# Merge stage with token chunks outside and weight slices inside, and its up-projections from rounded parts

## The diff under test

The loops of the merge stage change places: the chunk is outside and the slice inside, so step i = 8c + m, and each slice is loaded and split three times. The up-projections are made like the gates: the branch outputs and the up-weights are split into a rounded part and a rest (`mixed_hi`, `mixed_lo` once per chunk; `wy_hi`, `wy_lo` once per step), and three float32r products replace one float32 product. TensorE signals the gates (`mg_g`) apart from the end of the step (`mg_mm`). ScalarE and VectorE run the 24 steps written out, not in a loop. The first three blocks of w_o are loaded later, after two chunks, into the place of `oswT`. Some semaphores of a later stage are shared; nothing else of that stage changes.

```diff
+            for i in range(2, 3 * KD):
+                sp.wait_ge(s["mg_mm"], i - 1)
+                lift_in(i % KD, i % 2)
+                if i == 2 * KD + 1:
+                    for k in range(3):
+                        sp.dma_start(wo_raw[k], quarters(A["w_o"][:, k * D:(k + 1) * D])).then_inc(s["wo_in0"], 16)
...
-            def weights_hi(n, slot, count, free=True):
-                act.wait_ge(s[f"lw_in{slot}"], count)
-                if free:
-                    act.wait_ge(s["mg_mm"], n)
-                nc.scalar.copy(z_hi[slot], z_raw[slot]).then_inc(s["w_hi"], 1)
-            weights_hi(0, 0, 32, free=False)
+            def weights_hi(i):
+                act.wait_ge(s[f"lw_in{i % 2}"], 32 * (i // 2 + 1))
+                nc.scalar.copy(z_hi[i % 2], z_raw[i % 2]).then_inc(s["w_hi"], 1)
+                if i >= 2:
+                    act.wait_ge(s["mg_mm"], i - 1)
+                nc.scalar.copy(wy_hi[i % 2], wy[i % 2]).then_inc(s["w_hi"], 1)
+            def mixed_hi(c):
+                c0, w0 = MC[c]
+                for j in range(2):
+                    nc.scalar.copy(o_hi[c][j], o_raw[j][:, :, c0:c0 + w0]).then_inc(s["ot_hi"], 1)
+            weights_hi(0)
             rg(11)
-            def merge(m2_, slot, split=True):
-                for c in range(3):
-                    g = 3 * (2 * m2_ + slot) + c
-                    q = (3 * slot + c) % 2
-                    bz = lift[4 * q:]
-                    act.wait_ge(s["mg_mm"], g + 1)
-                    for j in range(2):
-                        nc.scalar.activation(g2b[:, q, j, 0:MC[c][1]], bz[j][:, 0:MC[c][1]], ACT.Sigmoid).then_inc(s["mg_s"], 1)
-                    if c == 0 and split:
-                        weights_hi(g, 1 - slot, 32 * (m2_ + 1 + slot))
-            with act.Fori(0, KD // 2 - 1) as m2_:
-                merge(m2_, 0)
-                merge(m2_, 1)
-            merge(KD // 2 - 1, 0)
-            merge(KD // 2 - 1, 1, split=False)
+            act.wait_ge(s["rg_r"], 12)
+            mixed_hi(0)
+            for i in range(3 * KD):
+                c, m = divmod(i, KD)
+                bz = lift[4 * (i % 2):]
+                act.wait_ge(s["mg_g"], i + 1)
+                for j in range(2):
+                    nc.scalar.activation(g2b[:, i % 2, j, 0:MC[c][1]], bz[j][:, 0:MC[c][1]], ACT.Sigmoid).then_inc(s["mg_s"], 1)
+                if i + 1 < 3 * KD:
+                    weights_hi(i + 1)
+                if m == 1 and c < 2:
+                    mixed_hi(c + 1)
...
-            def weights_lo(m, slot):
-                dve.wait_ge(s["w_hi"], m + 1)
-                nc.vector.tensor_tensor(z_lo[slot], z_raw[slot], z_hi[slot], ALU.subtract).then_inc(s["w_lo"], 1)
-            weights_lo(0, 0)
+            def weights_lo(i):
+                dve.wait_ge(s["w_hi"], 2 * i + 1)
+                nc.vector.tensor_tensor(z_lo[i % 2], z_raw[i % 2], z_hi[i % 2], ALU.subtract).then_inc(s["w_lo"], 1)
+                dve.wait_ge(s["w_hi"], 2 * i + 2)
+                nc.vector.tensor_tensor(wy_lo[i % 2], wy[i % 2], wy_hi[i % 2], ALU.subtract).then_inc(s["w_lo"], 1)
+            def mixed_lo(c):
+                c0, w0 = MC[c]
+                for j in range(2):
+                    dve.wait_ge(s["ot_hi"], 2 * c + j + 1)
+                    nc.vector.tensor_tensor(o_lo[j][:, :, c0:c0 + w0], o_raw[j][:, :, c0:c0 + w0], o_hi[c][j], ALU.subtract
+                                            ).then_inc(s["ot_lo"], 1)
+            weights_lo(0)
             rg(11)
-            def merge(m, slot, split=True):
-                for c in range(3):
-                    g = 3 * m + c
-                    q = (3 * slot + c) % 2
-                    by = lift[4 * q:]
-                    if c == 1 and split:
-                        weights_lo(m + 1, 1 - slot)
-                    dve.wait_ge(s["mg_s"], 2 * g + 2)
-                    for j in range(2):
-                        w0 = MC[c][1]
-                        link(nc.vector.tensor_tensor(g2b[:, q, 2 + j, 0:w0], by[2 + j][:, 0:w0], g2b[:, q, j, 0:w0], ALU.mult))
-                    n = w0 // P
-                    a, b = (g2b[:, q, 2 + j, 0:n * P].rearrange("p (t c) -> p t c", t=n) for j in range(2))
-                    last = nc.vector.tensor_tensor(mT[:, 3 * c:3 * c + n, bass.ds(m, 1), :].rearrange("p t o c -> p t (o c)"),
-                                                   a, b, ALU.add)
-                    if c == 2:
-                        last = nc.vector.tensor_tensor(mTs[:, bass.ds(m, 1), :], g2b[:, q, 2:3, n * P:w0],
-                                                       g2b[:, q, 3:4, n * P:w0], ALU.add)
-                    last.then_inc(s["mg_r"], 1)
-            with dve.Fori(0, KD // 2 - 1) as m2_:
-                link.loop(m2_, 12)
-                merge(2 * m2_, 0)
-                merge(2 * m2_ + 1, 1)
-            link.end(KD // 2 - 1)
-            merge(KD - 2, 0)
-            merge(KD - 1, 1, split=False)
+            mixed_lo(0)
+            for i in range(3 * KD):
+                c, m = divmod(i, KD)
+                q, w0 = i % 2, MC[c][1]
+                by = lift[4 * q:]
+                if i + 1 < 3 * KD:
+                    weights_lo(i + 1)
+                if m == 1 and c < 2:
+                    mixed_lo(c + 1)
+                dve.wait_ge(s["mg_s"], 2 * i + 2)
+                dve.wait_ge(s["mg_mm"], i + 1)
+                for j in range(2):
+                    link(nc.vector.tensor_tensor(g2b[:, q, 2 + j, 0:w0], by[2 + j][:, 0:w0], g2b[:, q, j, 0:w0], ALU.mult))
+                n = w0 // P
+                a, b = (g2b[:, q, 2 + j, 0:n * P].rearrange("p (t c) -> p t c", t=n) for j in range(2))
+                last = nc.vector.tensor_tensor(mT[:, 3 * c:3 * c + n, m, :], a, b, ALU.add)
+                if c == 2:
+                    last = nc.vector.tensor_tensor(mTs[:, m, :], g2b[:, q, 2, n * P:w0], g2b[:, q, 3, n * P:w0], ALU.add)
+                last.then_inc(s["mg_r"], 1)
...
-            def merge(m2_, slot, free):
-                pe.wait_ge(s["w_lo"], 2 * m2_ + slot + 1)
-                for c in range(3):
-                    g = 3 * (2 * m2_ + slot) + c
-                    if free or 3 * slot + c >= 2:
-                        pe.wait_ge(s["mg_r"], g - 1)
-                    elif c == 0:
-                        pe.wait_ge(s["rg_r"], 12)
-                    bs = lift[4 * ((3 * slot + c) % 2):]
-                    c0, w0 = MC[c]
-                    cols = slice(c0, c0 + w0)
-                    for j in range(2):
-                        for k in range(KD):
-                            wc = slice((KD * j + k) * P, (KD * j + k + 1) * P)
-                            for n, (w, x) in enumerate(((z_hi, hT_hi[k]), (z_hi, hT_lo[k]), (z_lo, hT_hi[k]))):
-                                mm(bs[j][:, 0:w0], w[slot][:, wc], x[:, cols], start=k == 0 and n == 0,
-                                   stop=k == KD - 1 and n == 2)
-                    for j, src in enumerate((oretT, oswT)):
-                        for k in range(H):
-                            last = mm(bs[2 + j][:, 0:w0], wy[slot][:, (4 * j + k) * P:(4 * j + k + 1) * P], src[:, k, cols],
-                                      start=k == 0, stop=k == H - 1)
-                    last.then_inc(s["mg_mm"], 1)
-            merge(0, 0, False)
-            merge(0, 1, False)
+            def merge(c, m2_, slot):
+                i = KD * c + 2 * m2_ + slot
+                pe.wait_ge(s["w_lo"], 2 * i + 1)
+                if not isinstance(i, int) or i >= 2:
+                    pe.wait_ge(s["mg_r"], i - 1)
+                elif i == 0:
+                    pe.wait_ge(s["rg_r"], 12)
+                bs = lift[4 * slot:]
+                c0, w0 = MC[c]
+                cols = slice(c0, c0 + w0)
+                for j in range(2):
+                    for k in range(KD):
+                        wc = slice((KD * j + k) * P, (KD * j + k + 1) * P)
+                        for n, (w, x) in enumerate(((z_hi, hT_hi[k]), (z_hi, hT_lo[k]), (z_lo, hT_hi[k]))):
+                            last = mm(bs[j][:, 0:w0], w[slot][:, wc], x[:, cols], start=k == 0 and n == 0,
+                                      stop=k == KD - 1 and n == 2)
+                last.then_inc(s["mg_g"], 1)
+                pe.wait_ge(s["w_lo"], 2 * i + 2)
+                for j in range(2):
+                    pe.wait_ge(s["ot_lo"], 2 * c + j + 1)
+                    for k in range(H):
+                        wc = slice((H * j + k) * P, (H * j + k + 1) * P)
+                        for n, (w, x) in enumerate(((wy_hi, o_hi[c][j][:, k]), (wy_hi, o_lo[j][:, k, cols]),
+                                                    (wy_lo, o_hi[c][j][:, k]))):
+                            last = mm(bs[2 + j][:, 0:w0], w[slot][:, wc], x, start=k == 0 and n == 0,
+                                      stop=k == H - 1 and n == 2)
+                last.then_inc(s["mg_mm"], 1)
+            merge(0, 0, 0)
+            merge(0, 0, 1)
```

(67 more changed lines are left out.)

## What the kernel has to compute

```python
za, zb = h @ w_in[:, za_cols], h @ w_in[:, zb_cols]      # 1032x1024 @ 1024x1024 each
y_ret = (o_ret * silu(rg)) @ w_up_ret                    # 1032x512  @ 512x1024
y_swa = o_swa @ w_up_swa                                 # 1032x512  @ 512x1024
merged = sigmoid(za) * y_ret + sigmoid(zb) * y_swa
x = x + g1 * (merged @ w_o)                              # the next stage
```

## Where the time went without the edit

| | before |
|---|---|
| time, median of 3 (range) | 1347.52 us (1339.08 to 1347.98) |
| span of the profiled execution | 1342.7 us |
| TensorE busy, whole span | 1217.0 us (91%) |
| VectorE, ScalarE busy | 750.3 us (56%), 509.1 us (38%) |
| merge stage, 512 to 804 us: TensorE busy | 292.00 of 292.00 us |
| merge stage: VectorE, ScalarE busy | 52.05 us, 31.30 us |
| merge stage: granted TensorE clock, DMA rate | 1.00, 43 GB/s |
| idle of TensorE just before the stage's first products | 2.0 us, until VectorE's last retention gating (L1295) |
| load of one 1 MB gate slice, issue to landing | 5.0 us |

### Its profile

The page is one execution under the profiler, slowest core; times in us unless marked ns, Lnnn a source line. Parts: engine busy times, 40 slices in busy tenths (PEclk is TensorE's granted clock), DMA queues, the critical chain, the costliest instruction groups (busy, mean ns, idle before and its releaser), DMA issues.

```text
span 1342.7 us, 18152 instructions
## 1 busy us (share of the span) xinstructions
PE 1217.0 (91%) x6849; PEld 937.8 (70%) x6849; DVE 750.3 (56%) x1437; ACT 509.1 (38%) x862; POOL 152.3 (11%) x169
## 2 busy tenths in 40 slices
PE   4789999999998999999999998998499999998965
PEld 1777677676775798888888886886367766665632
DVE  1865656665667342221122216447599988888937
ACT  2733323333233221111011103112188887777732
POOL 1300000000000000000000001110122233324301
PEclk9899999999998999999999998999599999999978
DMA  9542221422222032111111004234699999999754
GB/s 355 214 165 90 84 102 69 151 86 88 87 83 84 38 129 94 48 47 48 47 47 47 0 5 185 79 124 174 227 326 374 364 370 356 359 364 365 272 224 174
DMA packets 53662, 219.75 MB, mean 164 GB/s; under 512 B 7960, under 2 KB 15712, under 8 KB 45018
## 3 DMA queue, kind: packets, MB, share of 16 engines
q1 hardware_dynamic: 45138, 197.25, 39.8%
q0 software_dynamic: 7536, 18.42, 4.1%
q10 hardware_dynamic: 928, 3.28, 0.6%
HBM read 202.03 MB, written 24.72 MB: 169 GB/s over the span
## 4 chain that ended last, share of the span: by engine, by line
PE 73%; DVE 10%; DMA 10%; issue 3%; ACT 3%; SPq 1%; POOL 0%; POOLq 0%; DVEq 0%; ACTq 0%
PE p L1722 13%; PE p L1959 10%; PE p L2067 10%; DMA G<-in_we 7%; PE p L1963 6%; PE psS L1986 4%; PE psS L2086 4%; PE p L1895 3%; PE psS L1959 3%; PE p L1986 3%; PE psS L1963 2%; DMA D<-in_w_qkv 1%; PE p L1800 1%; PE psS L1773 1%; DVE E L1091 1%
## 5 line engine op out<-in xcount | busy, mean ns | idle before, releaser
L1722 PE MATMUL p<-A 128*128 128x512 f32 (+3 forms) x1080 | 258.0, 386 | 10.2 <-DVE A L1102 10.2
L1722 PEld LDWEIGHTS p<-A 128*128 128x128 f32 (+1 forms) x1080 | 174.5, 182 | 62.3 <-issue 12.7
L2067 PE MATMUL p<-C 128*96 128x512 f32 x768 | 195.5, 407 | 16.3 <-DVE C L1607 16.3
L2067 PEld LDWEIGHTS p<-C 128*96 128x96 f32 x768 | 123.4, 166 | 73.0 <-issue 26.0
L1497 DVE TENSOR_TENSOR C<-G,C 128x2048 fp32r<-128x2048 f32 x64 | 146.2, 2284 | 24.6 <-ACT C L961 24.6
L1362 DVE TENSOR_TENSOR work<-p,work 128x384 f32<-128x384 f32 (+1 forms) x36 | 18.6, 516 | 238.0 <-ACT work L892 237.6
L1959 PE MATMUL p<-A,B 128*128 128x384 f32 (+1 forms) x864 | 142.7, 323 | 2.0 <-DVE M L1295 2.0
L1959 PEld LDWEIGHTS p<-A,B 128*128 128x128 f32 x864 | 137.0, 188 | 4.5 <-issue 2.2
L961 ACT CAST C<-G 128x2048 fp32r<-128x2048 f32 x62 | 118.7, 1915 | 21.1 <-DMA G<-in_we 13.9
L2086 PE MATMUL psS<-C 128*96 128x512 f32 x384 | 97.3, 402 | 2.0 <-DVE C L1619 2.0
L1963 PE MATMUL p<-M 128*128 128x384 f32 (+1 forms) x288 | 87.2, 452 | 0.0
(11 more groups left out here) (284 smaller groups left out, 1766.8 us busy)
## 6 DMA issues: line engine op xcount, KB each, us to landing
G<-in_we SPq DMA_DIRECT2D x96, 1024.0 KB, 19.6
M<-in_w_ada SPq DMA_DIRECT2D x8, 2048.0 KB, 8.1
M<-in_x SPq DMA_DIRECT2D x18, 512.0 KB, 4.9
M<-in_rope SPq DMA_DIRECT2D x45, 192.0 KB, 2.4
D<-in_w_qkv SPq DMA_DIRECT2D x4, 2048.0 KB, 10.5
F<-in_lift SPq DMA_DIRECT2D x8, 1024.0 KB, 5.0
M<-y_dram SPq DMA_DIRECT2D x8, 1024.0 KB, 11.9
M<-in_w_ada SPq DMA_DIRECT2D x8, 768.0 KB, 9.9
```

The source lines that it names most:

```text
L1722: last = mm(out, x[k][:, t0:t0 + rows], y(k), start=k == 0 and j == 0, stop=k == KD - 1 and j == 2)
L2067: last = mm(up_bank[slot][0:CAP, :], x[:, k, :], kcols(w, k), start=k == 0 and j == 0, stop=k == KD - 1 and j == 2)
```

## Timing with the edit

Slower: a run takes 1.6% more time than it did.

| | before | after |
|---|---|---|
| time, median (range), 4 runs each | 1347.75 us (1339.08 to 1349.73) | 1368.31 us (1367.95 to 1368.45) |
| ratio after / before, 95% interval | | 1.0156 (1.013 to 1.0182) |
| span of the profiled execution | 1342.7 us | 1366.6 us |
| TensorE, VectorE, ScalarE busy | 1217.0, 750.3, 509.1 us | 1213.4, 821.9, 568.0 us |
| merge stage, first product to last | 511.87 to 804.28: 292.4 us | 512.50 to 826.89: 314.4 us |

The kernel became 1.6% slower. TensorE does less than before and the span is 23.9 us longer; 22.0 us of that lie in the merge stage. What lies ahead of the stage grew by 0.6 us. What follows it took 538.4 us before and 539.7 us after; in the profiled executions of the six kernels of this document it took 537.7 to 543.7 us, so 1.3 us of difference is nothing to explain.

A forecast was written before the change was run, and what follows sets the result against it. It took each merge step to be bound by gate products, then the next slice's split: 16 x 0.24 + 8 x 1.7 = 17.5 us, less 2.3, plus 1.2, gives +16 us; 1363 us, range 1352 to 1373.

The forecast's parts named there:

- The saving of three products for one: Merge stage, TensorE alone: three rounded products replace each float32 up-projection, saving 16 x 0.96 + 8 x 0.64, or 20 us.
- The step set by the split: Merge stage: gate products, split chain and 0.3 us restart make wide steps 13.8 against 13.56 us, narrow 11.1 against 9.39.
- The stalls: Merge stage: TensorE should stand about 1.1 us in a wide step and 2.3 us in a narrow one.
- the forecast's own terms: Merge stage: sigmoids to copy 0.8, copy 1.92, subtraction 2.29, with handovers 5.1 us, against 4.2 or 2.9 us of cover.
- The start: Start of the merge stage: up-weights' split comes ahead of the last retention gating on VectorE, plus 1.2 us.
- Loads of 36 instead of 12 MB: Merge stage: a 1 MB slice lands in 5.0 us, within a step's gate products and stall; the split should not wait.
- The sum, +16 us: Whole kernel: 17.5 us from the steps, less 2.3 for the last step, which splits nothing, plus 1.2 at the start.
- The way to the other side: Merge stage: sigmoids and copy start earlier, the split hides behind the up-projections, 20 us saved, 1328 us; chance of faster 0.08.

## Review

### Why the prediction was right

The forecast was slower, 1363 us within 1352 to 1373; 1368.3 us was measured. The main cause is the one it named, and the runs show it: the next gate slice is rounded by ScalarE only after the sigmoids of the current step, and then needs VectorE's subtraction, while only the shortened up-projections cover that time. The stage with the change took 314.4 us instead of 292.4 us, and in it TensorE stood still 28.8 us for that subtraction. With the rounding moved ahead of the sigmoids and nothing else in the changed kernel touched, the kernel fell from 1368.3 to 1338.9 us; with the gate slice also loaded as soon as its place is free, to 1327.1 us, 1.5% below the kernel before.

- **The saving of three products for one, put at 20 us:** right. With no wait left, the stage took 272.0 instead of 292.4 us, 20.4 us less. A float32 product of 384 columns takes 645 ns, three float32r products 525 ns. In the change as made almost none of it arrives: the loop exchange alone, with the old float32 products, took 1366.3 us (stage 308.3 us), the whole change 1368.3 us (stage 306.7 us without its half-clock stretches).
- **The step set by the split, 13.8 us for a step of 384 columns and 11.1 us for one of 264:** right. Measured 13.79 and 11.03 us in the change without the clock's part, and 13.79 and 11.05 us in the loop exchange alone. The stalls were put at 1.1 and 2.3 us beside it; the forecast's own terms give 0.9 and about 2.1 us, and 0.93 and 2.0 us were measured. Its sum goes by the steps, so this did not enter. After each of the 23 stalls the gate products took 0.25 to 0.28 us longer, where 0.3 us was forecast.
- **The start, put at +1.2 us because VectorE splits the up-weights ahead of the last gating that TensorE waits for:** the wait was right, half of it arrived. TensorE's idle time before the stage grew from 1.95 to 3.09 us, but the stage began only 0.6 us later.
- **Loads of 36 instead of 12 MB free of cost:** right for this order, on a smaller margin than the 5.0 us it reckoned with. The copy waits for both parts of a slice, and the second landed 5.9 us after its issue. ScalarE never waited for a load before a copy in the change; it did once, 0.4 us, in the loop exchange alone, and once the rounding came ahead of the sigmoids TensorE waited behind a load in four of the eight steps of 264 columns. The traffic itself cost nothing: the loop exchange with early split and loads, at three times the traffic, took 1346.3 against 1347.5 us of the kernel before (ratio 0.9991, 0.9972 to 1.001).
- **The sum, +16 us:** too small, by a term that it lacked: the clock. Nothing was set down for it, and the granted clock fell to 0.50 in five stretches, one just after the stage's first products started and four in steps of 264 columns after stalls of about 2 us, 1.53 us each, 7.7 us together. With it the sum is 23.7 us, against 23.9 us between the profiled spans and 20.6 us between the medians. The 0.2 us between the first two is closer than such a sum can claim: the spans of fourteen other executions of the kernel before lie between 1340.7 and 1351.2 us.
- **The way to the other side, the split hidden behind the up-projections (1328 us):** did not happen in the change, but the kernel rearranged so that it did hide took 1327.1 us.

What stays open is which stalls bring the clock down. The change had seven stalls of 1.95 to 2.04 us, and four of them were followed by a half-clock stretch. The loop exchange alone had none; its stalls in the same steps were shorter, six of 1.39 us and one of 1.91 us. But the length of the stall alone does not decide: with the rounding ahead of the sigmoids a stretch followed a stall of 1.85 us and none followed one of 2.01 us, and with the gate slice also loaded early there was none at the stage's start after 3.1 us of idleness, where the change had one after the same 3.1 us. No run was made to tell what decides.

### What to carry to other kernels

When a change makes the work of the busiest engine shorter, look for the preparation of the next step that this work used to cover, and follow it back through the order of each engine's own instructions: here a 1.9 us copy stood behind an instruction that it did not depend on, and that order alone was worth 29 us. A load that a preparation needs in every step is best started by the event that frees its buffer, not by the step's last result: that brought 11.8 us more, from 1338.9 to 1327.1 us. In the sum, give stalls of about 2 us that recur in every step a price for the clock as well; here it was 1.53 us after four of the seven such stalls.

### What the runs showed of the hardware

- The half clock followed some of the stalls of 2 us and not others, within one kernel: gate products of the same shape took 7.65 us at 758.18 and 6.12 us at 781.76, after stalls of the same kind. The Trainium skill, "TensorE: Matmul & The Clock Gate", Part 1, says of the slow products at a kernel's start that their number varies from run to run with the phase of the gate; here the variation is within one execution, and its cause no run tells.
- A restart costs 0.25 us beyond the wait itself: 48 products of 384 columns took 8.66 us after a stall and 8.41 us without one. The loop exchange alone took 8.66 us for them too, in steps where the profile shows no idle time of TensorE ahead of them; there the subtraction ends just as the up-projections do.
- Traffic of 129 GB/s beside back-to-back products did not slow them: 292.2 us for the stage at 129 GB/s, 292.4 us at 43 GB/s.
